# Reordering VectorE's and GpSimd's work in the token mixer of a hybrid encoder layer on eight cores

## The chip, the cores and the metric

The kernel runs on all 8 cores of one Trainium2 chip. Each core computes one block of 128 of the 1024 tokens of the output, and nothing passes between the cores: every core computes for itself what it needs of the other blocks (the first feed-forward layer and the mixer's keys for all 1024 tokens). The metric is device time in microseconds (us) of the slowest core. Below, PE is TensorE, DVE is VectorE, ACT is ScalarE, POOL is GpSimd and SP is the engine whose queue issues the loads.

## The reference

One encoder layer on x of 1024 tokens by 1024 features, in float32:

```python
h = h + 0.5 * rms_norm(swiglu(rms_norm(h, ffn1_norm_pre), ffn1_w1, ffn1_w2), ffn1_norm_post)
u = rms_norm(h, mix_norm_pre)
mix = token_mixer(u, ...)      # z = u @ w_in, split into aq, ak, av, mq, mk, mv, mo, mg, bg
h = h + rms_norm(mix, mix_norm_post)
h = h + 0.5 * rms_norm(swiglu(rms_norm(h, ffn2_norm_pre), ffn2_w1, ffn2_w2), ffn2_norm_post)
gate = sigmoid(rms_norm(h, ple_norm_pre) @ w_ple_gate)
h = h + rms_norm((p @ w_ple_proj) * gate, ple_norm_post)
```

The mixer has two branches. One is windowed attention (8 heads). The other is an mLSTM with 4 heads, forwards and backwards: its queries and keys (mq, mk) go through a depthwise convolution over 5 tokens and a silu, its gates (mg, 16 columns) give log weights that are summed along the tokens in both directions, and its output is normalised and gated by mo. The branches are merged with the gates bg.

## The kernel before

**Split products.** Every float32 product is made of three float32r products: a weight block of 128x1024 in w_raw is split into a high part, w_hi, and a rest, w_lo = w_raw - w_hi, and PE runs hi*hi, hi*lo and lo*hi (lines 461 to 463). ACT makes every high part (L443). The low part is made by DVE (L447), or, for the blocks listed in the tuple POOL_LO_SIG, by POOL (L452). There are four places for split blocks (b % 4): ACT may write the high part of block b only when PE has consumed block b-4, and PE waits for a block's low part.

**The stream of blocks.** SP loads the blocks in a fixed order into a few raw places, each load after the split of the block that was there: queries of the attention (B_AQ, 4 blocks), its keys and values (B_KV, 2), the mLSTM queries (B_MQ, one block a head), the mLSTM gates (B_MG, one), the mLSTM keys (B_MK, one block a head), then 24 blocks of the output gate and the merge gates (B_SIG + 0 to 23; called gate blocks 0 to 23 below), and more behind. POOL makes the low parts of gate blocks 0, 1, 2, 4, 5, 7, 9 and every second one from there.

**The order of the work** is written out by hand: one function per engine calls the steps of every stage in the order in which that engine runs them, and `splits(b)` in such a list makes all splits up to block b. An engine runs its list strictly in that order, and a wait at one step holds everything behind it. Semaphores order the engines among each other.

**The end of the mixer's norms** (about 685 to 718 us). For each of eight token blocks, DVE scales the FFN output (post_norm, L1254), adds it to the residual (mix_add, L1260), scales again (pre_norm, L1266), PE transposes the result (mix_turn, L1313), ACT keeps its high part (mix_keep, L1241) and DVE its rest (mix_rest, L1272). ACT makes the sums of squares that the scalings wait for (square_root, L1228). Blocks are numbered 0 to 7 in the order in which they are made. In project_pe PE runs, for each mLSTM head h, the queries' product of block B_MQ+h and then the transposes of block h+4. The transposes of block 6 go where block 4's result lay and wait for mix_rest of block 4; the gates' product of block B_MG comes behind the transposes of block 7.

**The mLSTM gates and keys** (about 718 to 800 us). PE makes the keys of one head after the other (B_MK+h, 48 products each), and ACT takes each with bias and middle tap out of PSUM (keys_left, L1528). DVE adds the other four taps in convolve_keys: for every tap one large instruction out of PSUM and one small one over the edges of the blocks (both L1557), after four tiny ones (L1542 to L1545). The keys of the fourth head go where the second head's lay, so PE waits there until the second head's convolution is through. Between the convolutions DVE runs the gates' chain on 64 rows: gates_dve_b (a min, two pieces of the forward sum, the backward sum at L1611 and a subtraction at L1613), gates_dve_c (12 steps, ending at L1637), and, when ACT has made the high parts of the results (gates_parts_act, L1646 to L1651), the rests of two of them (gates_parts_dve, L1658 and L1660). These parts are what PE's next stage waits for:

```python
pe.wait_ge(row_dve, ROW_STEPS + 2)
```

**The weights and scores.** In weights_pe PE makes nine groups of exponents' arguments (v = 0 to 8, lines 1680 to 1683) from the parts, with two places for results, so that group v waits for ACT's exponential of group v-2 (L1693). Products of gate blocks 4 to 7 (sig_pe) are put between them; gate blocks 0 to 3 come ahead. Then scores_pe multiplies keys and queries (L1708) when the silu of all four heads' keys is done (key_silu, L1533).

## Time and profile before

| what | us |
|---|---|
| median of 3 runs (slowest core) | 1076.39 |
| lowest and highest of them | 1076.33, 1078.97 |
| the profiled execution's own time | 1077.71 |
| its span, from the first to the last instruction of the slowest core (core 5) | 1075.9 |
| spans of the eight cores in it | 1062.8 to 1075.9 |
| PE busy in that span | 1023.4 (95%) |
| DVE busy | 801.9 (75%) |
| ACT busy | 548.8 (51%) |
| POOL busy | 195.5 (18%) |

All rows are of core 5. The profiled execution was 1.3 us above the median, and 1.8 us of its time lay around the span. In a timeline each row gives the start of an instruction (or of a run of like ones) from the span's start, its duration, engine, line and operation, result and inputs, their count, and in brackets how long the engine stood idle before it and what ended that. Matmul ends are modelled, so PE's pace is read from the distance of two starts; other instructions overlap their neighbours by some tenths of a us at either end in the same way.

### The profile page before, as it was taken

Reading aid. Unit: us, or ns where it says so; the run is one execution under the profiler, and the core shown is the slowest. Engines: PE = TensorE matmul, PEld = TensorE weight load, DVE = VectorE, ACT = ScalarE, POOL = GpSimd, SP = SyncE. Lnnn points to the kernel's source line nnn. Section 1 sums busy time; section 2 is a strip of 40 time slices with the busy share of each in tenths; the row PEclk is TensorE's granted clock in tenths of the full one; section 3 lists DMA queues with packets and bytes.
Section 4 is the critical chain, followed back from the end, with each engine's and each line's share of the span. In section 5 each row is a group of like instructions: output and inputs, shape, how many; then the busy total and the mean of one; then the engine's idle time right before and its main releaser. Section 6 shows DMA issues by size and latency. Waiting matters only on the chain.

```text
span 1075.9 us, 13533 instructions; the slowest of 8 cores (1062.8 to 1075.9 us)
## 1 busy us (share of the span) xinstructions
PE 1023.4 (95%) x4781; PEld 844.2 (78%) x4781; DVE 801.9 (75%) x1074; ACT 548.8 (51%) x851; POOL 195.5 (18%) x164
## 2 busy tenths in 40 slices
PE   4889999999999999999999999999989999999987
PEld 3668888888888888887888888888767789778765
DVE  5867667667766766665778888876977936989887
ACT  5643333333333333344444475755464645788776
POOL 2602112202212220220000000036253423000000
PEclk9899999999999999999999999999989999999999
DMA  7024334243333524389887664794145579999992
GB/s 234 4 69 117 90 98 127 78 112 115 105 82 108 135 71 114 104 255 267 277 255 221 192 212 155 211 256 145 46 118 164 149 175 314 318 324 316 324 332 111
DMA packets 128178, 185.62 MB, mean 173 GB/s; under 512 B 8842, under 2 KB 65216, under 8 KB 128112
## 3 DMA queue, kind: packets, MB, share of 16 engines
q1 hardware_dynamic: 119664, 154.50, 48.8%
q0 software_dynamic: 8448, 30.27, 8.8%
q8 instruction: 38, 0.62, 0.2%
q14 instruction: 28, 0.23, 0.1%
HBM read 159.83 MB, written 24.90 MB: 172 GB/s over the span
## 4 chain that ended last, share of the span: by engine, by line
PE 73%; DVE 13%; DMA 6%; ACT 4%; issue 3%; SPq 0%; DVEq 0%; ACTq 0%
PE acc L461 23%; PE acc L463 23%; PE acc L462 23%; DVE w_lo L447 3%; DMA w_raw<-ffn_w 2%; DVE keys L1557 2%; DMA down_raw<-ffn_w 2%; ACT w_hi L443 1%; DVE item_lo L872 1%; PE acc L1714 1%; DMA x_in<-x 1%; PE acc L1708 1%; PE acc L2250 1%; DMA w_raw<-u_dram 1%; PE acc L764 1%
## 5 line engine op out<-in xcount | busy, mean ns | idle before, releaser
L447 DVE TENSOR_TENSOR w_lo<-w_raw,w_hi 128x1024 fp32r<-128x1024 f32 x134 | 172.1, 1307 | 42.1 <-ACT w_hi L443 40.9
L443 ACT ACTIVATE w_hi<-w_raw 128x1024 fp32r<-128x1024 f32 x150 | 156.5, 1057 | 72.3 <-PE acc L463 37.4
L461 PE MATMUL acc<-S_hi,item_hi 128*128 128x512 f32 x352 | 137.6, 391 | 0.2 <-DVE S_lo L689 0.2
L463 PE MATMUL acc<-S_hi,item_lo 128*128 128x512 f32 x352 | 137.2, 390 | 0.0
L462 PE MATMUL acc<-S_lo,item_hi 128*128 128x512 f32 x352 | 137.2, 390 | 0.0
L461 PE MATMUL acc<-item_hi 128*128 128x512 f32 x308 | 121.1, 393 | 2.2 <-DVE item_lo L872 2.2
L463 PE MATMUL acc<-item_hi,item_lo 128*128 128x512 f32 x308 | 120.6, 391 | 0.0
L462 PE MATMUL acc<-item_lo,item_hi 128*128 128x512 f32 x308 | 120.4, 391 | 0.0
L872 DVE TENSOR_TENSOR item_lo<-item_f,item_hi 128x512 fp32r<-128x512 f32 x88 | 75.9, 862 | 59.2 <-ACT item_hi L857 59.2
L461 PE MATMUL acc<-A_hi,item_hi 128*128 128x512 f32 x264 | 104.7, 397 | 5.2 <-ACT p_x L997 3.8
L857 ACT ACTIVATE item_hi<-down_raw 128x512 fp32r<-128x512 f32 x110 | 67.1, 626 | 77.4 <-PE acc L463 63.8
L462 PE MATMUL acc<-A_lo,item_hi 128*128 128x512 f32 x264 | 104.1, 394 | 0.0
L463 PE MATMUL acc<-A_hi,item_lo 128*128 128x512 f32 x264 | 104.0, 394 | 0.0
L872 DVE TENSOR_TENSOR item_lo<-down_raw,item_hi 128x512 fp32r<-128x512 f32 x110 | 78.3, 730 | 30.5 <-ACT item_hi L857 30.1
L872 DVE TENSOR_TENSOR item_lo<-quarter,item_hi 128x512 fp32r<-128x512 f32 x66 | 60.3, 917 | 23.8 <-ACT item_hi L857 23.8
L461 PEld LDWEIGHTS acc<-S_hi,item_hi 128*128 128x128 f32 x352 | 66.3, 188 | 14.2 <-issue 0.6
L462 PEld LDWEIGHTS acc<-S_lo,item_hi 128*128 128x128 f32 x352 | 66.3, 188 | 13.8
L463 PEld LDWEIGHTS acc<-S_hi,item_lo 128*128 128x128 f32 x352 | 66.2, 188 | 13.8
L857 ACT ACTIVATE item_hi<-item_f 128x512 fp32r<-128x512 f32 x88 | 55.5, 631 | 32.1 <-DVE item_f L893 18.1
L461 PEld LDWEIGHTS acc<-item_hi 128*128 128x128 f32 x308 | 58.2, 189 | 14.7 <-DVE item_lo L872 2.6
L463 PEld LDWEIGHTS acc<-item_hi,item_lo 128*128 128x128 f32 x308 | 58.2, 189 | 12.2
L462 PEld LDWEIGHTS acc<-item_lo,item_hi 128*128 128x128 f32 x308 | 58.3, 189 | 12.1
(364 smaller groups left out, 2092.4 us busy)
## 6 DMA issues: line engine op xcount, KB each, us to landing
w_raw<-ffn_w SPq DMA_DIRECT2D x66, 512.0 KB, 13.9
w_raw<-w_in SPq DMA_DIRECT2D x46, 512.0 KB, 6.1
quarter<-ffn_w SPq DMA_DIRECT2D x88, 256.0 KB, 4.9
down_raw<-ffn_w SPq DMA_DIRECT2D x88, 256.0 KB, 5.5
down_raw<-hid_dram SPq DMA_DIRECT2D x77, 256.0 KB, 4.3
hid_dram<-hid_sum POOLq DMA_DIRECT2D x11, 1024.0 KB, 6.1
hid_dram<-hid_f POOLq DMA_DIRECT2D x11, 512.0 KB, 3.2
x_in<-x SPq DMA_DIRECT2D x8, 512.0 KB, 11.4
```

What stands on the lines that cost most here:

```text
L443: nc.scalar.activation(w_hi[:, b % SPLIT, :], w_raw[raw_slot(b)][:, :], ACT.Copy).then_inc(whi_ready, 1)
L447: nc.vector.tensor_tensor(w_lo[:, b % SPLIT, :], w_raw[raw_slot(b)][:, :], w_hi[:, b % SPLIT, :].bitcast(F32), ALU.subtract).then_inc(wlo_ ...
L461: nc.tensor.matmul(acc, a_hi, b_hi, start=first, stop=False, skip_group_check=more)
L462: nc.tensor.matmul(acc, a_hi, b_lo, start=False, stop=False, skip_group_check=more)
L463: return nc.tensor.matmul(acc, a_lo, b_hi, start=False, stop=last, skip_group_check=more)
L764: mm = nc.tensor.transpose(turn_place(i)[:, k * P:(k + 1) * P], turn_source(x, b)[:, k * P:(k + 1) * P], ident[:, :])
L857: nc.scalar.activation(item_hi[:, m % SLOTS, :], item_source(m), ACT.Copy).then_inc(f1_hi, 1)
L872: nc.vector.tensor_tensor(item_lo[:, m % SLOTS, :], item_source(m), item_hi[:, m % SLOTS, :].bitcast(F32), ALU.subtract).then_inc(f1_lo, 1)
L1557: nc.vector.scalar_tensor_tensor(out=keys[:, h, :, cols], in0=src, scalar=tap(k, MH + h), in1=keys[:, h, :, cols], op0=ALU.mult, op1=ALU.a ...
L1708: mm = nc.tensor.matmul(bank(VB + b)[:, h * P:(h + 1) * P], keys[:, h, b, :], q_feat[:, h, :], start=True, stop=True)
L1714: mm = nc.tensor.matmul(DEN, den_sel[:, v, MH - 1 - h:MH - 1 - h + ROWS], weighed[:, v, h * P:(h + 1) * P], start=(v == 0 and h == 0), sto ...
L2250: return nc.tensor.matmul(late[3][:, cols], src[:, cols], by[:, :], start=first and k % 4 == 0, stop=not first and k % 4 == 3)
```

## The change

Two places of the program are reordered; nothing is computed differently, and one split passes from POOL to DVE.

In the norms, DVE makes the low part of B_MQ+2 ahead of the residual sums of blocks 6 and 7 instead of behind them, and mix_rest of block 4 comes ahead of pre_norm of block 6 instead of behind pre_norm of block 7.

In the gates, the last two steps of gates_dve_b (backward sum and subtraction) become a function of their own, gates_dve_back, which DVE runs behind the second head's convolution. The low part of gate block 4 goes from POOL to DVE. DVE makes the low parts of gate blocks 3 and 4 within the third head's convolution, behind its third and fourth tap. ACT makes the high part of gate block 4 ahead of keys_left of the fourth head. POOL makes the low parts of gate blocks 5 and 7 only when gates_parts_dve is done. PE multiplies gate block 4 ahead of the weights, and block 5 after group 6 instead of group 7.

```diff
-POOL_LO_SIG = tuple(B_SIG + n for n in (0, 1, 2, 4)) + tuple(range(B_SIG + 5, B_UT + SPLIT, 2))
+POOL_LO_SIG = tuple(B_SIG + n for n in (0, 1, 2)) + tuple(range(B_SIG + 5, B_UT + SPLIT, 2))
...
-        def convolve_keys(dve, h):
+        def convolve_keys(dve, h, between=lambda n: None):
...
                                                    in1=keys[:, h, :, cols], op0=ALU.mult, op1=ALU.add
                                                    ).then_inc(conv_step, 1)
+                between(n)
...
                                               R_LF[FW, S - 1:P - 1:-1], R_SUM[FW, 0:1], ALU.add, ALU.add))
+
+        def gates_dve_back(dve):
+            step = row_stepper(dve)
+            own_zero = own_rows[:, 5, 0:1]
             step(nc.vector.tensor_tensor_scan(R_SUM[BW, :], own_zero[BW, :].to_broadcast([32, S]), R_LF[BW, :], 0.0,
                                               ALU.add, ALU.add))
             step(nc.vector.tensor_tensor(R_LI, R_LI, R_LF, ALU.subtract))
...
             pool.dma_start(window[:, :], table("window")).then_inc(window_in, 16)
-            for b in POOL_LO_SIG[3:6]:
+            pool.wait_ge(row_dve, ROW_STEPS + 2)
+            for b in POOL_LO_SIG[3:5]:
                 split_lo_pool(pool, b)
             pool.wait_ge(arg_done, VB)
             pool.dma_start(mlstm_gain[:, :], row("mlstm_norm")).then_inc(mgain_in, 16)
-            for b in POOL_LO_SIG[6:]:
+            for b in POOL_LO_SIG[5:]:
                 split_lo_pool(pool, b)
...
             gates_parts_act(act)
-            splits(B_SIG + 3)
+            splits(B_SIG + 4)
             keys_left(act, 3)
...
             post_norm(dve, 7)
+            splits(B_MQ + 2)
             mix_add(dve, 6)
             mix_add(dve, 7)
-            splits(B_MQ + 2)
+            mix_rest(dve, 4)
             pre_norm(dve, 6)
             splits(B_MQ + 3)
             pre_norm(dve, 7)
-            mix_rest(dve, 4)
             mix_rest(dve, 5)
...
             convolve_keys(dve, 1)
+            gates_dve_back(dve)
             splits(B_SIG)
             dve.wait_ge(tables_in, 16 * 4)
             gates_dve_c(dve)
             assert row_steps[0] == ROW_STEPS
             splits(B_SIG + 2)
-            convolve_keys(dve, 2)
-            splits(B_SIG + 3)
+            convolve_keys(dve, 2, lambda n: splits(B_SIG + 1 + n) if n in (2, 3) else None)
             gates_parts_dve(dve)
...
-            for m in range(4):
+            for m in range(5):
                 sig_pe(pe, m)
 
             def between(v):
-                for m in {4: (4,), 7: (5,), 8: (6, 7)}.get(v, ()):
+                for m in {6: (5,), 8: (6, 7)}.get(v, ()):
                     sig_pe(pe, m)
```

On DVE at the end of the norms, as a piece of the difference (a row is a line of the kernel, an operation, result and inputs; w_raw_107 is at this place the raw block of B_MQ+2, res_more the residuals of blocks 6 and 7, the u_lo row mix_rest of block 4, the two last rows pre_norm of block 6):

```order
 L1254 SCALAR_TENSOR_TENSOR yacc<-yacc,norm_cols,gain_a 128x1024
+L447 TENSOR_TENSOR w_lo<-w_raw_107,w_hi 128x1024
 L1260 TENSOR_TENSOR res_more<-res_more,yacc 128x1024 x2
-L447 TENSOR_TENSOR w_lo<-w_raw_107,w_hi 128x1024
+L1272 TENSOR_TENSOR u_lo<-acc,u_hi 128x8x128
 L1246 RECIPROCAL norm_cols<-norm_cols 128x1
 L1266 SCALAR_TENSOR_TENSOR yacc<-res_more,norm_cols,gain_b 128x1024
```

The split moved ahead of the two sums, and the rest of block 4 from behind two scalings to ahead of them.

On DVE from the third head's convolution to the gates' parts, before (from the split of gate block 3, which follows the convolution, to the first tap of the fourth head):

```order
L447 TENSOR_TENSOR w_lo<-w_raw_107,w_hi 128x1024
L1658 TENSOR_TENSOR gm_r<-row_a,gm_r 64x1152
L1660 TENSOR_TENSOR spread_r<-spread,spread_r 64x512
L1542 TENSOR_TENSOR edges<-acc,pads 128x7x2
L1543 TENSOR_TENSOR edges<-acc,pads 128x2
```

and now (from the third tap of the third head; w_raw_107 and w_raw_108 hold gate blocks 3 and 4):

```order
L1557 SCALAR_TENSOR_TENSOR keys<-acc,vecs,keys 128x8x127
L1557 SCALAR_TENSOR_TENSOR keys<-edges,vecs,keys 128x8
L447 TENSOR_TENSOR w_lo<-w_raw_107,w_hi 128x1024
L1557 SCALAR_TENSOR_TENSOR keys<-acc,vecs,keys 128x8x126
L1557 SCALAR_TENSOR_TENSOR keys<-edges,vecs,keys 128x8x2
L447 TENSOR_TENSOR w_lo<-w_raw_108,w_hi 128x1024
L1663 TENSOR_TENSOR gm_r<-row_a,gm_r 64x1152
L1665 TENSOR_TENSOR spread_r<-spread,spread_r 64x512
```

The split of gate block 3 stands one tap earlier, and that of block 4 is new on DVE, between the last tap and the gates' parts (lines from 1560 on are 5 higher in the changed kernel).

## Rows read from the trace of the kernel before

**Rows 1.** The page: the chain that ended last, shares of the span by engine.

```profile
PE 73%; DVE 13%; DMA 6%; ACT 4%; issue 3%; SPq 0%; DVEq 0%; ACTq 0%
```

**Rows 2.** Waits of PE, 700 to 800 us: total, times, longest.

```profile
PE acc L1680 <- DVE spread_r L1660: 4.5, 1, 4.5
PE acc L1313 <- DVE u_lo L1272: 2.3, 1, 2.3
PE acc L461 <- DVE keys L1557: 1.6, 1, 1.6
```

**Rows 3.** Timeline of DVE at the end of the norms.

```profile
703.93 2.36 DVE L1260 TENSOR_TENSOR res_more<-res_more,yacc 128x1024 f32<-128x1024 f32 x2
...
710.35 1.28 DVE L1266 SCALAR_TENSOR_TENSOR yacc<-res_more,norm_cols,gain_b 128x1024 f32<-128x1024 f32 x1
711.55 2.35 DVE L1272 TENSOR_TENSOR u_lo<-acc,u_hi 128x1024 fp32r<-128x1024 f32 x2
```

**Rows 4.** Timeline of PE there: block 6's transposes, head 3's queries, the gates.

```profile
712.92 1.06 PE L1313 MATMUL acc<-ident,yacc 128*128 128x128 f32 x8 [2.28 <-DVE u_lo L1272]
713.74 0.37 PE L461 MATMUL acc<-u_hi,w_hi 128*128 128x260 f32 x1
...
717.51 0.48 PE L461 MATMUL acc<-u_hi,w_hi 128*128 128x512 f32 x1
```

**Rows 5.** Timeline of ACT up to the first head's keys.

```profile
707.94 1.05 ACT L443 ACTIVATE w_hi<-w_raw 128x1024 fp32r<-128x1024 f32 x1
...
726.94 1.06 ACT L443 ACTIVATE w_hi<-w_raw 128x1024 fp32r<-128x1024 f32 x1 [6.00 <-DMA w_raw<-w_in]
728.71 1.11 ACT L1573 ACTIVATE row_a<-acc,gate_bias 64x1024 f32<-64x1024 f32 x1 [0.70 <-PE acc L463]
...
740.40 1.21 ACT L1528 ACTIVATE keys<-acc,vecs 128x1024 f32<-128x1024 f32 x1 [1.52 <-PE acc L463]
```

**Rows 6.** Timeline of DVE from the first head's convolution to the scores.

```profile
743.24 1.82 DVE L1557 SCALAR_TENSOR_TENSOR keys<-edges,vecs,keys 128x16 f32<-128x16 f32 x1
...
753.38 2.28 DVE L1611 TENSOR_TENSOR_SCAN row_c<-own_rows,row_b 32x1024 f32<-32x1024 f32 x1
755.70 1.22 DVE L1613 TENSOR_TENSOR row_a<-row_a,row_b 64x1024 f32<-64x1024 f32 x1
...
774.52 0.23 DVE L1557 SCALAR_TENSOR_TENSOR keys<-edges,vecs,keys 128x16 f32<-128x16 f32 x1
...
780.27 3.43 DVE L1658 TENSOR_TENSOR gm_r<-row_a,gm_r 64x1152 fp32r<-64x1152 f32 x1
783.62 2.82 DVE L1660 TENSOR_TENSOR spread_r<-spread,spread_r 64x512 fp32r<-64x512 f32 x1
...
792.57 1.22 DVE L447 TENSOR_TENSOR w_lo<-w_raw,w_hi 128x1024 fp32r<-128x1024 f32 x1
800.46 1.89 DVE L1726 SCALAR_TENSOR_TENSOR weighed<-acc,weighed 128x512 f32<-128x512 f32 x3 [6.66 <-PE acc L1708]
```

**Rows 7.** Timeline of POOL there.

```profile
779.57 6.33 POOL L452 TENSOR_TENSOR w_lo<-w_raw,w_hi 128x1024 fp32r<-128x1024 f32 x2 [3.81 <-ACT w_hi L443]
795.21 2.40 POOL L452 TENSOR_TENSOR w_lo<-w_raw,w_hi 128x1024 fp32r<-128x1024 f32 x1 [9.31 <-ACT w_hi L443]
```

**Rows 8.** Timeline of PE: the weights' first product and the scores' first.

```profile
786.50 0.79 PE L1680 MATMUL acc<-heads_r,gm_r 128*128 128x512 f32 x1 [4.54 <-DVE spread_r L1660]
...
799.37 0.83 PE L1708 MATMUL acc<-q_feat,keys 128*128 128x128 f32 x6
```

**Rows 9.** Timeline of ACT: the ninth exponential and the fourth head's silu.

```profile
796.83 0.60 ACT L1693 ACTIVATE weighed<-acc 128x512 f32<-128x512 f32 x1 [0.73 <-PE acc L1681]
...
798.74 1.06 ACT L1533 ACTIVATE keys<-keys 128x1024 f32<-128x1024 f32 x1
```

**Rows 10.** One stretch: us, PE busy (instructions), granted clock, DMA share, GB/s.

```profile
786.50:790.70 4.20, 4.20 (x9) 0.50 0.43 125
```

**Rows 11.** Stretch of the later stages: PE, PEld, DVE, ACT, POOL, clock, DMA.

```profile
895.00:910.00 15.00, 15.00 (x103) 13.95 (x103) 10.91 (x11) 9.11 (x12) 6.45 (x2) 1.00 1.01 325
```

## The prediction

> **What bounds the kernel now.** I read the chain that ended last first: it lies 73% on PE and 13% on DVE [rows 1], so a us saved counts where PE stands still and DVE is what it waits for. The list of PE's waits in the mixer names such places [rows 2]: 4.5 us in front of the weights (L1680) for the gates' parts, 2.3 us in front of block 6's transposes (L1313) for a mix_rest, and 1.6 us in front of the fourth head's keys for a convolution. Then I read the timelines there, of DVE and PE for the norms [rows 3, 4], of ACT for what could hold the keys [rows 5], of DVE and POOL for the gates [rows 6, 7], of PE and ACT for the weights [rows 8, 9]. What the reader is to see: between 743 and 786 us [rows 6] DVE stands on the path with hardly a pause, and 6.2 us of it are two subtractions (L1658, L1660) that should be short.
>
> A difference of 0.3%, 3.2 us here, is about what a measurement of this kernel can tell from no change.
>
> **1. The norms: 2.0 us.** Block 6's transposes wait for mix_rest of block 4, which starts at 711.55 [rows 3], and run at 712.92 after 2.28 us idle [rows 4]. From the end of post_norm of block 7 (703.93) I lay DVE's steps in the new order, a split or sum at 1.14 us (two sums fill 2.36 with their overlap [rows 3]), a rest at 1.18 (two in 2.35), a scaling with its reciprocal at about 1.4 (1.28 and a small step, less the overlap): split to 705.1, sums to 707.3, rest of block 4 to 708.5, pre_norm of block 6 to 709.9. PE gets to the transposes at about 710 and finds both done, so the 2.28 us go. What is late next: the sums are one split later, so ACT's squares are, and behind them the high part of B_MQ+3, which started at 707.94 [rows 5]; it is now ready at about 710.1 and the low part at 711.3. Head 3's queries start at 711.4 instead of 713.74 [rows 4]. Behind it on DVE lie pre_norm of block 7 (712.7), two rests (715.0) and the gates' small split (0.5), so the gates' product starts at about 715.5 instead of 717.51: 2.0 us are left. The spills of blocks 6 and 7 on POOL, and what POOL does behind them, come about 1 us later; PE uses POOL's copies only with gate block 0, behind all four heads' keys.
>
> Does it reach DVE's chain? That begins with keys_left of the first head at 740.40, which had waited 1.52 us for PE [rows 5]. ACT's own queue allows 1.52 + 0.70 = 2.2 us from its row at 726.94 on, even if the load which that row waited for lands no earlier. So 2.0 us pass. Range 1.4 to 2.3.
>
> **2. The convolution ahead of the backward sum: nothing by itself.** The two steps moved cost 2.28 and 1.22 us [rows 6], 3.5 in all, so the second head is through 3.5 us earlier and PE's 1.6 us in front of the fourth head's keys [rows 2] go. But DVE runs both pieces either way, and the gates' chain ends when it did. What hides the gain is DVE; what it buys is that the fourth head's product ends earlier against DVE, so that ACT may write the high parts of gate blocks 3 and 4 in time for DVE (they need the places of the block before them by four). By my walk the high part of block 3 is ready 4.5 us after the gates' chain ends, and DVE comes to it after four tiny steps and three taps, 4.8 us. That is tight, with 0.3 us to spare.
>
> **3. The gates' parts: 2.9 us.** L1658 takes 3.43 and L1660 2.82 us, from 780.27 to 786.44 with their overlap 6.2 [rows 6], while POOL makes two splits from 779.57, 6.33 us long where one alone takes 2.40 [rows 7]. The engines take turns: DVE's first subtraction ends after POOL's first split, DVE's second when POOL's second has ended. A free subtraction of 64x1024 in SBUF is the row of 1.22 us [rows 6]; by elements L1658 would take 1.37 and L1660 0.7, together 2.05. With POOL held until they are done, 4.15 us go. Gate block 4's split now costs DVE 1.22 ahead of them (as at 792.57). Net 2.9 us.
>
> POOL's three earlier splits (gate blocks 0 to 2) are not held back. They meet other DVE steps than before, since the two convolutions' places change. Such a meeting is priced by the small tap at 743.24, 1.82 us where the same shape took 0.23 at 774.52 [rows 6], so a loss of 1.6; a split that meets nothing costs nothing, one met at its start 2.4 [rows 7]. At half of that for a meeting by chance, three cost 3.6 us before as after, so this term is 0, between a gain and a loss of 3.6; as the three will hardly all go one way, I take a gain of 2 to a loss of 2 for the range.
>
> **4. The weights: 0.8 us.** The stage starts 786.50 - 2.0 - 2.9 = 781.6. Before, it took 12.87 us to the scores at 799.37 [rows 8]. Its first 4.2 us had a granted clock of 0.50 [rows 10], the 1.2 GHz level, after the 4.54 us idle. Now the idle before it is under 1 us and two shorter ones lie around gate blocks 3 and 4, so I expect 2.4 GHz. That helps little, since ACT's nine exponentials of 0.60 us [rows 9], with two high parts of 1.05 [rows 5] between them, then set the pace. Gate block 4's product is gone from the stage (6 matmuls, 1.4 us). But gate block 6's low part stays on DVE behind the fourth head's convolution, which took 786.5 to 792.57 [rows 6], 6.1 us: 8.2 us into the stage at best. Block 7's is POOL's, after ACT's sixth exponential, by my walk from 7 us on for 2.4 [rows 7]; they can meet. If they do and DVE is first, block 7's product ends 12.1 us in; unmet, 11.0. The silu of the fourth head's keys, which ends 3.0 us behind the start of the ninth exponential [rows 9], is through at about 11.3 and hides behind either. I take 12.1: 0.8 us. Range 0 to 1.9.
>
> TensorE's clock is where a rule speaks against this term: the Trainium skill, TensorE: Matmul & The Clock Gate, section What's actually happening, says that the throttled clock is the default and that activity releases it. By it the stretch before the weights, in which PE still stands idle about half the time, could leave the stage at 1.2 GHz as before, and then this term is near its lower end, 0. No row shows PE half idle there.
>
> **Behind it: all of it passes on.** The scores, attention and value stages wait on one another by semaphores, with no fixed time in them; from about 895 us the loads run at a DMA share of 1.01, 325 GB/s [rows 11], and they start when places come free, so they start earlier too. POOL holds one split fewer, and the queue of SP only follows the splits.
>
> **The sum.** 2.0 + 0 + 2.9 + 0 + 0.8 = 5.7 us. The profiled execution of 1077.7 becomes 1072.0; it was 1.3 above the median, and from the median of 1076.4 the prediction is **1070.7**.
>
> **The rivals.**
>
> *A. The meetings move instead of going (0.18).* Held back, POOL's splits of gate blocks 5 and 7 now meet the fourth head's convolution and the split of gate block 6. For it: the small taps and that split are of the kind that waited. Against: DVE stood idle for 6.66 us behind that split [rows 6], so it has room, and the large taps read PSUM. If block 6's split loses to POOL's it ends 10.6 us into the stage and block 7's product 13.3 in, 0.4 longer than before instead of 0.8 shorter; with another 1.5 lost to the three early splits 5.7 - 1.2 - 1.5 = 3.0 us are left, 1073.4. The Trainium skill, SBUF: State Buffer, section Who interferes with whom, has the rule: a DVE instruction with two SBUF inputs and a GpSimd one that reads SBUF exclude each other for the whole instruction, and the order of issue decides who waits. By that rule what is saved at L1658 is paid by whatever stands at the new place.
>
> *B. More than counted (0.11).* The stage runs at 2.4 GHz without a meeting (1.9 instead of 0.8) and two of the three early splits fall beside large taps (1.6 more): 8.4 us, 1068.0.
>
> *C. Swallowed later (0.06).* If the last stage is set by the loads and their stream does not start earlier, the gain ends as waits for loads there: 1076. The loads run full from 895 us on [rows 11]; against it, what frees their places lies behind the scores and moves with them.
>
> *D. Slower (0.03).* DVE's list now has two waits for ACT's high parts ahead of the gates' parts, and the high part of gate block 4 needs PE to be done with gate block 0, which comes behind the fourth head's keys. Whatever delays those keys now holds DVE, the parts and the weights, one us for one. The slack: this high part is wanted 7.4 us after the end of the gates' chain and ready at 5.4. Only if the fourth head's product ended over 5 us after that end would it cost anything (by my walk it ends with it), and some 14 after for 1080. Nothing in the profile makes it so late.
>
> That the change does not do what it says can be left out: the order of the instructions shows every move.
>
> **How the numbers follow.** My forecast has 0.62, with A 0.18, B 0.11, C 0.06 and D 0.03. The likeliest gives 1070.7. Range: the bounds of the terms (1.4 + 2.9 - 2 + 0 = 2.3 us and 2.3 + 2.9 + 2 + 1.9 = 9.1 us) give 1067.3 to 1074.1, which takes in A and B; C and D are outside, with 0.1 of sizes beyond them. Faster by over 3.2 us (below 1073.2): my forecast with nearly all of it, B, and half of A, 0.80. Within 3.2 us: half of A, most of C and a bit of the forecast, 0.16. Slower: 0.04.
>
> **What would show it.** In the profile after: PE's wait in front of L1313 gone and the gates' product some 2 us earlier; the first head's keys_left near 738.4; no wait of PE for a convolution; L1658 and L1660 (there 5 lines on) at about 1.4 and 0.7 us; PE's wait before the weights under 1 us and a granted clock of 1.00 in them; the weights' start near 781.6 and the scores' near 793.7 on a core that starts like this one. The prediction is wrong if L1658 and L1660 stay long, if DVE waits in the third head's convolution for ACT, or if the scores come 5 us earlier and the end does not.

## The result and the profile after

The changed kernel took 1072.79 us (median of 7 runs), the kernel before 1078.97 us on the same chip (7 runs). The ratio is **0.9959 [0.9943, 0.9975]**, some 4.4 us less [2.7 to 6.1]. Laid on the 1076.39 us of the forecast, that is 1072.0 [1070.3 to 1073.7]; 1070.7 was forecast. The ratio leaves out the runs in which TensorE's clock on a die was held down and its cores took longer (three of the seven of each kernel, which is why the two medians differ by more than 4.4 us), and as the clock was held down in all runs from the fifth experiment on (0.85 to 0.97 on average in the profiled ones, 0.99 in those above), these are compared only with runs on the same chip, and by the cores of one die where the two dies differ.

The profiled execution took 1072.34 us, its span on core 1, the slowest, 1070.5. PE's waits between 700 and 800 us on that core, which answer to [rows 2] (total, times, longest):

```profile
PE acc L461 <- DVE w_lo L447: 5.0, 2, 4.6
PE acc L1685 <- ACT weighed L1698: 0.7, 1, 0.7
PE acc L461 <- POOL w_lo L452: 0.6, 1, 0.6
```

The three waits of [rows 2] are gone, as forecast. The wait for a split of DVE was there before, ahead of gate block 3 as now, but shorter (core 5 of the kernel before, the line of its list of waits and the row):

```profile
PE acc L461 <- DVE w_lo L447: 1.6, 2, 1.4
780.29 0.50 PE L461 MATMUL acc<-w_hi,own_hi 128*128 128x512 f32 x1 [1.35 <-DVE w_lo L447]
```

That it would grow to 4.6 us was not forecast. In all, PE's waits in this stretch fall from 10.2 to 6.3 us. Where they stand shows PE's timeline in the change (rows left out between them):

```profile
709.18 0.39 PE L461 MATMUL acc<-u_hi,w_hi 128*128 128x260 f32 x1 [0.34 <-DVE w_lo L447]
...
713.25 0.50 PE L461 MATMUL acc<-u_hi,w_hi 128*128 128x512 f32 x1
...
777.49 0.79 PE L461 MATMUL acc<-w_hi,own_hi 128*128 128x512 f32 x1 [4.62 <-DVE w_lo L447]
...
781.93 0.50 PE L1685 MATMUL acc<-heads_r,gm_r 128*128 128x512 f32 x1
...
792.18 0.50 PE L461 MATMUL acc<-w_hi,own_hi 128*128 128x512 f32 x1 [0.59 <-POOL w_lo L452]
...
793.68 1.95 PE L1713 MATMUL acc<-q_feat,keys 128*128 128x128 f32 x16
```

The reader is to see, against [rows 4, 8]: head 3's queries wait 0.34 us where block 6's transposes had waited 2.28; PE now stands idle ahead of gate block 3 (777.49) and no longer ahead of the weights (781.93). That the weights and scores start so near the 781.6 and 793.7 of the forecast is chance: core 1 came to post_norm of block 7 at 700.48, core 5 of the kernel before at 702.73. With these 2.25 us added the weights are 2.6 us and the scores 2.2 us later than forecast. DVE on the same core, at the places of [rows 6]:

```profile
739.28 1.27 DVE L1557 SCALAR_TENSOR_TENSOR keys<-acc,vecs,keys 128x1016 f32<-128x1016 f32 x1
740.48 2.12 DVE L1557 SCALAR_TENSOR_TENSOR keys<-edges,vecs,keys 128x8 f32<-128x8 f32 x1
742.63 1.28 DVE L1557 SCALAR_TENSOR_TENSOR keys<-acc,vecs,keys 128x1016 f32<-128x1016 f32 x1
743.82 0.22 DVE L1557 SCALAR_TENSOR_TENSOR keys<-edges,vecs,keys 128x8 f32<-128x8 f32 x1
...
752.51 2.08 DVE L1557 SCALAR_TENSOR_TENSOR keys<-edges,vecs,keys 128x8 f32<-128x8 f32 x1
...
761.09 3.30 DVE L1622 TENSOR_TENSOR row_d<-row_c,row_a 64x1024 f32<-64x1024 f32 x1
...
779.92 1.35 DVE L1663 TENSOR_TENSOR gm_r<-row_a,gm_r 64x1152 fp32r<-64x1152 f32 x1
781.20 0.68 DVE L1665 TENSOR_TENSOR spread_r<-spread,spread_r 64x512 fp32r<-64x512 f32 x1
...
783.51 0.88 DVE L1557 SCALAR_TENSOR_TENSOR keys<-edges,vecs,keys 128x16 f32<-128x16 f32 x1
```

and POOL beside it, which answers to [rows 7]:

```profile
740.16 2.40 POOL L452 TENSOR_TENSOR w_lo<-w_raw,w_hi 128x1024 fp32r<-128x1024 f32 x1
752.16 2.39 POOL L452 TENSOR_TENSOR w_lo<-w_raw,w_hi 128x1024 fp32r<-128x1024 f32 x1 [9.61 <-ACT w_hi L443]
760.71 2.61 POOL L452 TENSOR_TENSOR w_lo<-w_raw,w_hi 128x1024 fp32r<-128x1024 f32 x1 [6.15 <-ACT w_hi L443]
...
781.97 2.39 POOL L452 TENSOR_TENSOR w_lo<-w_raw,w_hi 128x1024 fp32r<-128x1024 f32 x1 [12.28 <-DVE spread_r L1665]
788.94 3.19 POOL L452 TENSOR_TENSOR w_lo<-w_raw,w_hi 128x1024 fp32r<-128x1024 f32 x1 [4.58 <-ACT w_hi L443]
```

The kernel before, core 5, at the same places (the small tap that met the first split is in [rows 6], 743.24):

```profile
742.63 2.40 POOL L452 TENSOR_TENSOR w_lo<-w_raw,w_hi 128x1024 fp32r<-128x1024 f32 x1 [1.59 <-ACT w_hi L443]
756.40 2.77 POOL L452 TENSOR_TENSOR w_lo<-w_raw,w_hi 128x1024 fp32r<-128x1024 f32 x1 [11.38 <-ACT w_hi L443]
766.78 2.39 POOL L452 TENSOR_TENSOR w_lo<-w_raw,w_hi 128x1024 fp32r<-128x1024 f32 x1 [7.60 <-ACT w_hi L443]
...
758.55 0.66 DVE L1557 SCALAR_TENSOR_TENSOR keys<-edges,vecs,keys 128x16 f32<-128x16 f32 x1
766.82 1.08 DVE L1624 TENSOR_REDUCE own_rows<-row_b 64x1 f32<-64x896 f32 x1
767.93 1.52 DVE L1626 TENSOR_TENSOR_SCAN own_rows<-row_d,own_rows 32x128 f32<-32x128 f32 x1
```

Read DVE and POOL together. The gates' parts take 1.35 and 0.68 us where they took 3.43 and 2.82: POOL starts gate block 5 only at 781.97. But each of POOL's three earlier splits begins while DVE is at, or just ahead of, an instruction with two inputs in SBUF, and that instruction gets through only when the split has ended: the small tap of 740.48 lasts to 742.60, POOL's split to 742.56; the subtraction of 761.09 ends 1.07 us behind the split of 760.71. The three lose 1.9 + 1.85 + 2.1 = 5.85 us (small taps take 0.22, the subtraction 1.21 undisturbed).

Stage by stage, medians over the eight cores (from the start of a mark to the start of the next, read from every core's timeline to about 0.1 us; the four columns on the right are runs 1 to 4 below, on another chip):

| stage, us | before | change | norms alone | gates alone | low parts on DVE | no hold |
|---|---|---|---|---|---|---|
| norms: last FFN sum (L1133) to the last of block 7's transposes | 32.35 | 29.35 | 29.25 | 33.00 | 28.65 | 28.40 |
| to keys_left of the first head | 22.90 | 23.20 | 23.20 | 22.90 | 23.20 | 23.25 |
| gates' chain: to its last step (L1637) | 31.80 | 34.70 | 31.95 | 34.70 | 30.75 | 34.70 |
| to the weights | 14.30 | 11.50 | 14.30 | 11.80 | 13.85 | 13.20 |
| to the scores | 12.80 | 11.30 | 13.05 | 11.10 | 11.70 | 11.40 |

The differences of the change are -3.0, +0.3, +2.9, -2.8 and -1.5: together -4.1 us, which is what the ratio says within its interval.

### The profile page after: what moved, and what is told of

Its sections match the earlier page's. It is cut to its first block, busy times and chain, and to the rows that moved or that the text cites. A ratio compares the mean times of both kernels' runs of the same rounds, so it can differ in the third digit from the quotient of the medians.

```text
span 1070.5 us, 13535 instructions; the slowest of 8 cores (1058.7 to 1070.5 us)
## 1 busy us (share of the span) xinstructions
PE 1023.8 (96%) x4781; PEld 843.1 (79%) x4781; DVE 801.9 (75%) x1075; ACT 549.1 (51%) x851; POOL 191.9 (18%) x163
## 4 chain that ended last, share of the span: by engine, by line
PE 73%; DVE 13%; DMA 6%; ACT 4%; issue 3%; POOL 0%; SPq 0%; DVEq 0%; ACTq 0%
PE acc L461 23%; PE acc L462 23%; PE acc L463 23%; DVE w_lo L447 4%; DMA w_raw<-ffn_w 3%; DVE keys L1557 2%; DMA w_raw<-w_ple_gate 2%; ACT w_hi L443 2%; DMA x_in<-x 1%; PE acc L1719 1%; PE acc L1713 1%; DMA w_raw<-w_in 1%; PE acc L2255 1%; ACT junk L1228 1%; PE acc L764 0%
## 5 line engine op out<-in xcount | busy, mean ns | idle before, releaser
L857 ACT ACTIVATE item_hi<-quarter 128x512 fp32r<-128x512 f32 x66 | 41.3, 629 | 51.9 <-PE acc L463 51.9
L463 PEld LDWEIGHTS acc<-item_hi,item_lo 128*128 128x128 f32 x308 | 57.8, 188 | 12.2
```

What stands on the lines that cost most here:

```text
L463: return nc.tensor.matmul(acc, a_lo, b_hi, start=False, stop=last, skip_group_check=more)
L857: nc.scalar.activation(item_hi[:, m % SLOTS, :], item_source(m), ACT.Copy).then_inc(f1_hi, 1)
```

## The experiments

The theory after the result: the chain is longer because POOL's splits of gate blocks 0 to 2, which only the change's order moves, hold DVE. Its rivals: the low parts of DVE on the way to the weights, or their places, bound the stretch; or the gain is given back behind the scores.

**1. The norms alone** (the kernel before with these lines) and **2. the gates alone** (the change without them).

```diff
+            splits(B_MQ + 2)
             mix_add(dve, 6)
             mix_add(dve, 7)
-            splits(B_MQ + 2)
+            mix_rest(dve, 4)
...
-            mix_rest(dve, 4)
```

> The kernel before with the reordering of the norms alone (the low part of B_MQ+2 ahead of the residual sums, mix_rest of block 4 ahead of pre_norm of block 6). My theory, in which the two places are independent: the wait in front of block 6's transposes goes, the first head's keys come 2.0 to 2.7 us earlier, everything behind keeps its length, and the whole is 2.0 to 2.7 us shorter (ratio 0.9975 to 0.998). Rival, that the gain of the norms is taken back in the gates because DVE's chain then meets POOL's splits elsewhere: the stretch from the first head's keys to the gates' parts grows by 1 to 3 us and the whole moves by less than 1 us.

> The changed kernel with the norms in the old order. My theory: the stretch from the end of the gates' chain to the weights is 2.8 us shorter than before, the weights 1.5 us, and the stretch from the first head's keys to the end of the gates' chain is longer by what POOL's three early splits cost more there, 2 to 3 us: 1.3 to 2.3 us shorter in all (ratio 0.998 to 0.999). Rival, that the longer chain in the changed kernel comes from the earlier start that the norms give it: the chain keeps its 31.8 us and the whole is 4 us shorter (0.996).

Measured: 0.9979 [0.9967, 0.9991] and 0.9999 [0.9987, 1.0011], so -2.3 us [-3.6 to -1.0] and -0.1 [-1.4 to +1.2]. The two together give -2.4, by the middles less than the change, within the intervals. What follows: the norms' term holds, and the gates' part, forecast at 3.7 us, is worth little: the columns above, 2.9 us of longer chain against 2.5 and 1.7 of shorter stages, give -1.3, at the edge of the interval, and the 1.3 to 2.3 us that were expected of run 2 did not show in the whole. The rival of run 2 is out: with the norms as before the chain is as long, 34.70 us.

**3. Low parts of gate blocks 0 to 2 made by DVE.** POOL then has no split before the gates' parts.

```diff
-POOL_LO_SIG = tuple(B_SIG + n for n in (0, 1, 2)) + tuple(range(B_SIG + 5, B_UT + SPLIT, 2))
+POOL_LO_SIG = tuple(range(B_SIG + 5, B_UT + SPLIT, 2))
...
-            for b in POOL_LO_SIG[:3]:
-                split_lo_pool(pool, b)
...
```

> The changed kernel with the low parts of gate blocks 0, 1 and 2 made by DVE (block 0 behind the second head's convolution and the backward sum, 1 and 2 behind the gates' chain) instead of by POOL. My theory, that the 2.9 us by which DVE's chain from the first head's keys to the weights grew are meetings with POOL's three splits (5.9 us in all): without them the steps at 740, 752 and 761 us take their free 0.23, 0.23 and 1.21 us, three splits of 1.14 to 1.22 come on, and the weights start 2.2 to 2.4 us earlier than in the changed kernel, the whole 2 us earlier (ratio to before 0.994). Rival, that the order of the convolution and the backward sum lengthened the chain: nothing is won by it and three splits are added, so 3.5 us later than the changed kernel.

Measured: 0.9952 [0.9937, 0.9967]; the chain 30.75 us instead of 34.70. On its slowest core (5) the small taps and the subtraction at the places shown above:

```profile
741.60 0.90 DVE L1557 SCALAR_TENSOR_TENSOR keys<-edges,vecs,keys 128x16 f32<-128x16 f32 x1
...
752.53 0.23 DVE L1557 SCALAR_TENSOR_TENSOR keys<-edges,vecs,keys 128x16 f32<-128x16 f32 x1
...
761.86 1.21 DVE L1622 TENSOR_TENSOR row_d<-row_c,row_a 64x1024 f32<-64x1024 f32 x1
```

Without POOL's splits the same instructions are short; what is left (0.90 instead of 0.23) stands beside a POOL copy. The chain fell by 4.0 us although one split (1.1) was added to it and DVE now waits 0.1 to 0.8 us for the second head's keys. Two more splits stand on the way to the weights (13.85 instead of 11.50), so the whole gains little over the change: 0.8 us by the middles, within the intervals, where 2 were expected. By the chain, this is the run that shows the cause.

**4. No hold.** POOL's wait for the gates' parts taken away, all else as in the change.

```diff
-            pool.wait_ge(row_dve, ROW_STEPS + 2)
```

> The changed kernel without POOL's wait for the gates' parts. My theory: POOL makes gate block 5's low part as soon as its high part is there, at about 779 us, and meets DVE's split of block 4 or the first of the two gates' parts; the weights start 1.2 to 2.4 us later than in the changed kernel and the whole is as much longer. Rival, that moving block 4 from POOL to DVE alone freed the parts: no change.

Measured: 0.9974 [0.9961, 0.9988], the stage to the weights 13.20 us instead of 11.50. On core 4 POOL's split of gate block 5 (782.55, 2.98 us) and DVE's first part (783.32, 3.42 us) meet. The hold is worth 1.7 us; the third term stands.

**5 and 6. Large taps first**: in each convolution the four large taps ahead of the four small ones, so that a split of POOL has PSUM readers beside it; in 6 (second diff) POOL also holds gate block 2's split until the chain is done.

```diff
-                for cols, src in parts:
...
+                cols, src = parts[0]
...
+            for n, (k, (cols, src)) in enumerate(small):
...
```

```diff
-            for b in POOL_LO_SIG[:3]:
+            for b in POOL_LO_SIG[:2]:
...
+            pool.wait_ge(row_dve, ROW_STEPS)
+            split_lo_pool(pool, POOL_LO_SIG[2])
```

> The changed kernel with the taps of each convolution in another order: first the four large instructions out of PSUM, then the four small ones over the edges (in the third head, gate block 3's split behind the large ones, block 4's behind the small ones). The work is the same. My theory, that POOL's splits of gate blocks 0 and 1 cost the chain 1.9 us each because they meet a small tap (two inputs in SBUF): they now lie beside large taps and cost nothing, the stretch from the first head's keys to the end of the gates' chain is 34.7 - 3.7 = 31.0 us with up to 1.6 less or 0.5 more by where block 2's split falls, and the whole is 3 to 4 us shorter than the changed kernel (ratio to before 0.992 to 0.993). Rival, that a large tap beside a POOL split is slowed as well: the stretch stays at 34 us or more and the whole within 1 us of the changed kernel.

> As the run with the large taps first, and POOL also holds gate block 2's split until the gates' chain has ended, so that it lies beside the third head's large taps. My theory: the last of the three meetings goes too, the stretch to the end of the gates' chain is 28.9 us, the one from there to the weights stays at 11.5, and the whole is 5 to 6 us shorter than the changed kernel (ratio to before 0.990 to 0.991). PE gets block 2 some 2 us later, ahead of a wait of 4.6 us that it has anyway. Rival: PE's idle time, which grows with the earlier end of its keys or not, now bounds the weights, and no more than the gain of the run before is left.

Measured: no ratio; chains of 34.15 and 32.10 us, weights 12.30 and 11.60 behind them, where chains of 31.0 and 28.9 were expected. On cores 4 to 7 (clock 0.95) the medians are 1092.5 us before, 1090.3 in run 5 and 1086.9 in run 6. In both the meetings in the first two convolutions are all but gone (four large taps in 5.20 us, four small ones in 1.05 and 1.43), but DVE then reaches the second head before its keys are there. DVE's waits of that kind in run 6, core 4:

```profile
752.72 0.17 DVE L1542 TENSOR_TENSOR edges<-acc,pads 128x14 f32<-128x14 f32 x1 [1.30 <-ACT keys L1528]
...
764.71 0.17 DVE L1542 TENSOR_TENSOR edges<-acc,pads 128x14 f32<-128x14 f32 x1 [1.35 <-ACT keys L1528]
```

The second is new. In run 5 gate block 2's split still met a step of the chain (a subtraction of 64x128, 2.42 us instead of 0.28). So part of what the change loses by meetings would be a wait for PE in its order anyway: 0.1 to 0.8 us at full clock (run 3), 0.6 to 2.0 at the lower clock of runs 5 and 6.

**7. Scan first**: the backward sum ahead of the second head's convolution again. **8. Gate block 4's product** (second diff) behind group 4 of the weights, as before.

```diff
+            gates_dve_back(dve)
             convolve_keys(dve, 1)
-            gates_dve_back(dve)
```

```diff
-            for m in range(5):
+            for m in range(4):
...
-                for m in {6: (5,), 8: (6, 7)}.get(v, ()):
+                for m in {4: (4,), 6: (5,), 8: (6, 7)}.get(v, ()):
```

> The changed kernel with the second head's convolution back behind the backward sum and the subtraction. My prediction held this move for worth nothing by itself. My theory now, that it moved DVE's steps under POOL's splits: the stretch from the first head's keys to the end of the gates' chain falls from 34.7 to about 32 us, PE waits some 2 us again in front of the fourth head's keys without it counting, and the whole is 2 to 2.7 us shorter than the changed kernel (ratio to before 0.9935). Rival, that the move was needed for ACT to have gate block 3's high part in time: DVE waits in the third head's convolution and the stretch from the end of the gates' chain to the weights grows by as much as the other falls.

> The changed kernel with PE's product of gate block 4 back behind group 4 of the weights (its low part stays with DVE ahead of the gates' parts). Theory A, that the stretch from the weights to the scores fell from 12.8 to 11.3 us because this product left it: the stretch grows by 1.0 to 1.4 us and the whole with it. Theory B, that it fell because the weights' first products now run at 2.4 GHz: gate block 3 alone stands between PE's idle time and the weights, the clock is still low when they begin, and the stretch grows by 0.5 to 1.5 us with a granted clock near 0.5 in its first us. If neither matters, since ACT's exponentials set the pace, the stretch stays within 0.3 us.

Measured: no ratio (medians of cores 4 to 7: 1087.3 and 1090.0 us). In 7 the chain is 32.35 us and the weights 11.10 behind it, so the old order costs nothing in the third convolution. In 8 the scores start 12.2 us behind the weights (11.75 in run 7 and on most cores of two later runs of the change). Of its theories B came out. On seven cores the weights' first 2 us had a granted clock of 0.50 to 0.78 (0.79 to 1.00 in the change), and the stage took 12.2 to 12.8 us; on core 2 the clock was 1.00, and the stage took 11.75 us although the product stood behind group 4 there too. The first 4.2 us of the weights on cores 4 and 2 (us; PE, PEld, DVE, ACT and POOL busy, with counts; granted clock, DMA share, GB/s):

```profile
797.78:801.98 4.20, 4.20 (x11) 2.78 (x12) 4.09 (x9) 2.07 (x4) 2.38 (x1) 0.59 0.46 135
814.38:818.58 4.20, 4.11 (x15) 2.54 (x16) 4.09 (x9) 2.92 (x5) 2.39 (x1) 1.00 0.40 114
```

Gate block 4's new place is worth about half a us, and by the clock.

**9 to 12. Beside the change on one chip.** Run 9: scan first, large taps first, gate block 2 held. Runs 10 and 11 repeat 7 and 6, run 12 is the change.

> The change, with three things put together: the backward sum again ahead of the second head's convolution, in each convolution the four large taps ahead of the four small ones, and POOL's split of gate block 2 held until the gates' chain is done. Theory 1 (what the change lost ahead of the gates are meetings of POOL's splits of gate blocks 0 to 2 with small taps and 64-row steps, and nothing else): the gates' chain ends about 29 us behind the first head's keys_left instead of 34.7, the DVE waits nothing in the third convolution, the weights start about 11.5 us later as in the change, and the whole is 5 to 6 us under the change, 9 to 10 under the kernel before: a ratio near 0.991. Theory 2 (the low parts of gate blocks 0 to 4 bound the stretch through their places): with the second head's convolution later the fourth head's keys wait again, the high parts of gate blocks 3 and 4 come too late, the DVE waits for them by 2 to 4 us, and the ratio stays at that of the change, 0.996.

> The change with the backward sum again ahead of the second head's convolution, and nothing else. Theory 1: the order of these two pieces decides whether POOL's splits of gate blocks 1 and 2 stand beside small taps; with the old order the chain is 32 to 32.5 us long (34.7 in the change), the weights come as soon behind it, and the ratio is near 0.9935. Theory 2 (the second head's convolution has to be early so that the high parts of gate blocks 3 and 4 are in time): what the chain gains the DVE loses as waits in the third convolution, and the ratio stays near 0.996.

> The change with its own order of convolution and backward sum, in each convolution the four large taps ahead of the four small ones, and POOL's split of gate block 2 held until the gates' chain is done. Theory 1: the meetings go, but the DVE comes to the second head's keys before PE has made them, as they need 12 us from keys_left of the first head on; so 1 to 2 of the 5.8 us come back as a wait for keys_left, the chain is 30 to 31 us long, and the ratio is near 0.9925. Theory 2 (the meetings only hide that wait in the change and cost nothing by themselves): the chain stays at 33 us or more, and the ratio at 0.995 or above.

> The changed kernel itself, on the chip of the three others. Expected 0.9945 to 0.9975 of the kernel before, the chain of the gates 34.7 us behind the first head's keys_left, and the weights 11.5 us behind its end.

Measured on cores 4 to 7 (clock 0.92; median over the runs of the median core): before 1121.8, change 1116.2, run 10 1114.0, run 11 1113.1, run 9 1112.5 us; chains over the eight cores, in the order change, 10, 11, 9, 34.85, 32.90, 32.10 and 29.80 us. The order is Theory 1's, the sizes are smaller (2.2, 3.1 and 3.7 us under the change, where 5 to 6 were expected of run 9). On cores 0 to 3 (clock 0.88) the three are 2.5, 1.6 and 1.7 us under the change. And run 9's weights start 13.6 us behind its chain (12.9 on cores 4 to 7). In its third convolution (core 4) DVE's split of gate block 3 meets POOL's of block 2, which stood behind POOL's wait for the fourth head's keys:

```profile
811.67 2.51 DVE L447 TENSOR_TENSOR w_lo<-w_raw,w_hi 128x1024 fp32r<-128x1024 f32 x1
```

```profile
810.68 2.41 POOL L452 TENSOR_TENSOR w_lo<-w_raw,w_hi 128x1024 fp32r<-128x1024 f32 x1
```

**13 to 15. The held split put right.** Run 13 is run 9 with gate block 2's split ahead of that wait (the diff is against run 9); 14 is scan first again, 15 the change.

```diff
+            pool.wait_ge(row_dve, ROW_STEPS)
+            split_lo_pool(pool, POOL_LO_SIG[2])
             pool.wait_ge(*consumed(B_MK + MH - 1))
             pool.dma_start(window[:, :], table("window")).then_inc(window_in, 16)
-            pool.wait_ge(row_dve, ROW_STEPS)
-            split_lo_pool(pool, POOL_LO_SIG[2])
```

> As the ninth run (backward sum ahead of the second head's convolution, large taps ahead of small ones, POOL's split of gate block 2 behind the gates' chain), but with that split ahead of POOL's wait for the fourth head's keys, so that it stands beside the third head's large taps. Theory 1 (only where POOL's splits stand decides): the chain is 29.0 to 29.8 us long as in the ninth run, no split or small tap of the DVE in the third convolution is longer than 1.3 us, the weights start 11.5 to 12 us behind the chain instead of 13.6, and the whole is 5 us or more under the change, a ratio near 0.991. Theory 2 (the high parts of gate blocks 3 and 4 then come too late): the DVE waits in the third convolution, the weights start 13 us or more behind the chain, a ratio of 0.993 or above.

> The change with the backward sum again ahead of the second head's convolution, and nothing else. Theory 1: the chain is 32 to 33 us long (34.7 in the change), the weights start 11.1 us behind it, and the whole is 2 to 3 us under the change: a ratio near 0.9935. Theory 2 (the time is given back behind the weights): the scores come 2 us earlier and the end does not, a ratio of 0.996.

> The changed kernel itself, on the chip of the two others: 0.9945 to 0.9975 of the kernel before, chain 34.7 us, weights 11.5 us behind its end.

Measured on cores 0 to 3 (clock 0.97): before 1082.0 (11 runs, 1079.2 to 1086.0), change 1078.2 (8, 1074.8 to 1080.1), run 14 1076.2 (11, 1072.2 to 1077.6), run 13 1072.8 us (8, 1071.2 to 1075.7). POOL's three splits and DVE at those places in run 13, core 2:

```profile
748.87 2.38 POOL L452 TENSOR_TENSOR w_lo<-w_raw,w_hi 128x1024 fp32r<-128x1024 f32 x1
763.53 2.42 POOL L452 TENSOR_TENSOR w_lo<-w_raw,w_hi 128x1024 fp32r<-128x1024 f32 x1 [12.28 <-ACT w_hi L443]
776.46 2.42 POOL L452 TENSOR_TENSOR w_lo<-w_raw,w_hi 128x1024 fp32r<-128x1024 f32 x1 [10.52 <-DVE spread L1650]
```

```profile
747.60 5.19 DVE L1558 SCALAR_TENSOR_TENSOR keys<-acc,vecs,keys 128x1008 f32<-128x1008 f32 x4
752.83 1.05 DVE L1565 SCALAR_TENSOR_TENSOR keys<-edges,vecs,keys 128x16 f32<-128x16 f32 x4
...
761.83 5.20 DVE L1558 SCALAR_TENSOR_TENSOR keys<-acc,vecs,keys 128x1008 f32<-128x1008 f32 x4
767.06 1.05 DVE L1565 SCALAR_TENSOR_TENSOR keys<-edges,vecs,keys 128x16 f32<-128x16 f32 x4
...
776.83 5.20 DVE L1558 SCALAR_TENSOR_TENSOR keys<-acc,vecs,keys 128x1008 f32<-128x1008 f32 x4
```

All three splits lie beside large taps, take 2.4 us as when alone, and no tap is longer for them (four large ones 5.20 us in each convolution). On that die the weights start 11.6 us behind a chain of 29.8. On the other (clock 0.85) they start 13.9 behind it, with DVE waiting 1.0 to 1.3 us for gate block 3's high part in the third convolution, as Theory 2 has it, and runs 13 and 14 are only 2.2 and 1.8 us under the change.

**16 and 17. Runs 13 and 7 once more**, for a ratio of the whole.

> The thirteenth run's kernel again. On the one die of its chip that ran near full clock its cores were 9.2 us under the kernel before. Theory 1: the chain 29 to 29.8 us, the weights 11.6 us behind it, the whole 8 to 10 us under the kernel before, a ratio of 0.991 to 0.9925. Theory 2 (the slowest core does not follow the median of a die): a ratio of 0.9945 or above.

> The change with the backward sum again ahead of the second head's convolution. Theory 1: chain 32 to 33 us, weights 11.1 us behind it, the whole about 6 us under the kernel before, a ratio near 0.9945, between the change (0.996) and the run beside it. Theory 2: 0.996.

Measured: 0.9926 [0.9898, 0.9954] and 0.9937 [0.9917, 0.9957], both dies at 0.87 to 0.88 of the clock. By the middles both are under the change's 0.9959, but the intervals overlap with its own; that run 13 beats the change rests on the die of run 13, where the ranges overlap only between 1074.8 and 1075.7. At this clock run 16's weights start 13.1 us behind the chain, DVE waits 0.1 to 1.4 us for gate block 3's high part, and from 700 to 860 us PE waits 0.7 us in all on the slowest core (0.6 to 2.7 on the others): PE itself is then nearly the bound, and shortening DVE pays less.

## Why the forecast was right in direction and too large

- **Term 1, the norms, 2.0 us: right on the core whose rows were read, too small over the eight.** The wait went as walked: from post_norm of block 7 to the gates' product core 5 took 14.8 us before, and the cores take 12.8 in the change (13.3 on one). But on four cores of the kernel before TensorE's clock fell after the same 2.28 us idle, and block 6's transposes and head 3's queries took 6.1 us instead of 4.6. By the stages the term is 2.7 (3.0 less the 0.3 behind them), above the range of 1.4 to 2.3; alone 2.3 [1.0 to 3.6]. That stretch before, on cores 2 and 5 (columns as in run 8):

```profile
711.76:717.00 5.24, 5.24 (x31) 5.24 (x32) 2.61 (x6) 1.25 (x3) 1.14 (x3) 0.67 1.03 290
712.92:717.51 4.59, 4.59 (x40) 4.59 (x41) 2.62 (x6) 1.25 (x3) 1.14 (x3) 1.00 1.04 262
```
- **Term 2, the convolution ahead of the backward sum, "nothing by itself": the two steps only change places, as said, and PE's wait for the convolution is gone.** DVE never waited for a high part in the third convolution; nor did it with the old order (run 7), so what the move was to buy was not needed there. Only with the shorter chains of runs 9, 13 and 16 and a lower clock did it wait.
- **The step that failed is the one on POOL's three earlier splits:** "At half of that for a meeting by chance, three cost 3.6 us before as after, so this term is 0". It measured +2.9 us by the stage and 5.85 - 3.1 = +2.75 by the rows, outside the range of 2 that it was given. Before, the three met a small tap (1.59), a small tap (0.43) and a scan (1.05): 3.1. After, 5.85. These meetings are not chance: the kernel before has the same three on all eight cores, and they could be read from its trace. Gate blocks 1 and 2 start when ACT's high part is there, and that follows the silu and the keys of the heads. Counted from the first head's keys_left, the second head's convolution starts at 13.3 instead of 16.55 us; gate block 2's split comes at 24.55 instead of 26.4, just ahead of a 64x1024 subtraction, and block 1's, at 16.0 in both, meets a small tap at the split's start instead of near its end. Gate block 0's comes at 4.0 instead of 2.2, since POOL's copies ahead of it did not move with the norms; but in run 2, where it is at 2.2 again, the three cost 5.8 us too. On two cores of the change (6 and 7, chains of 33.2 us) they cost 4.4. Nor is half a split a fair price: a large tap shields at most its own 1.27 us, the small one behind it waits out the rest.

The accounts close. The chain less its meetings is nearly one length in four kernels (each row of one core):

| | chain, us | lost to POOL | rest |
|---|---|---|---|
| before (core 5) | 31.80 | 1.59 + 0.43 + 1.05 | 28.7 |
| change (core 1) | 34.70 | 1.9 + 1.85 + 2.1 | 28.85 |
| scan first (run 14, core 2) | 32.65 | 1.7 + 1.2 + 1.05 | 28.7 |
| low parts on DVE (run 3, core 5) | 30.75 | 0.65, and a wait of 0.15 for keys and a split of 1.1 | 28.85 |
| run 13 (core 2) | 29.75 | none | 29.75 |

Run 13's 0.9 us more are its order of taps: two convolutions of 6.6 us each (761.41 to 768.03 for the second on core 2), where the change's take 6.1 without a meeting (737.40 to 745.41, less 1.9).

- **Term 3, the gates' parts, 2.9 us: right.** The two took 1.35 and 0.68, and the stage to the weights is 2.8 shorter; without the hold 1.7 of it go again (run 4).
- **Term 4, the weights, 0.8 us: mis-sized, 1.5 measured,** within its range of 0 to 1.9. The walk put block 6's low part 8.2 us into the stage; its rows [rows 6] give 792.57 + 1.22 - 786.50 = 7.3, and with that the same walk ends at 11.2 instead of 12.1, where 11.3 was measured (median). The clock came back, as forecast, but not for the reason forecast: PE's idle time ahead of gate block 3 is one of 4.62 us, not a shorter one, and gate blocks 3 and 4 then take up the time at the lower clock (last section). Block 6's low part (788.67, 1.22 us) and block 7's split (788.94, 3.19) did meet, but POOL waited, and PE only 0.59 us for it. In the old place gate block 4's product costs about half a us, by the clock (run 8).
- **What passes on:** all of it. In the change the stages behind the scores are as long as before within 0.4 us (medians of the eight cores, which differ by 6 to 8 us among each other); the loads did not swallow the gain (rival C). Rival D's wait did not occur. Rival A was half right: nothing was lost at the new place of blocks 5 and 7 beyond a small tap (0.88 instead of 0.23), but its other half, a loss by the early three, came at 2.9 instead of 1.5.

In sum 2.7 + 0 - 2.9 + 2.8 + 1.5 = 4.1 against the 5.7 forecast. The mechanism of the norms and of the hold was right; the shortfall is the term set to nothing. That the total came as near as it did is luck in part: terms 1 and 4 gave 0.7 us more each than they were sized at. That the 2.9 us, when saved, reach the end was not measured at full clock: it rests on one die each of two chips, at clocks of 0.92 and 0.97 (2.0 to 2.2 us for the order alone, 5.4 for all three splits put beside large taps), and on ratios whose intervals are too wide to show it alone.

## What to carry to other kernels

A step that is moved moves every engine that is released behind it: where two engines exclude each other, walk the second engine's start times through the new order, instead of giving the meetings a mean price. A wait that holds the helper engine until a critical piece is done is cheap; so is placing its work beside instructions that read PSUM, and reordering many small instructions behind the large ones makes such a place. A wait of PE should be read on several cores before it is priced: the same 2.28 us cost 2.0 us on some and 3.5 on others here, by the clock behind it. A gain in one stage should be checked against the stage ahead of it, since the whole time shows only their difference.

## What the runs showed of the hardware that was not expected

- DVE's large taps (one input in PSUM, one in SBUF) run beside a POOL split at no cost (5.20 us for four with it, run 13, and without, the third convolution of run 5), while a small tap of 0.22 us, with two inputs in SBUF, waits for the end of the split, up to 2.2 us more. A reduction with one SBUF input (1.08 us beside a split at 766.78, before) was not held either. POOL waits in turn when DVE is first: its split of 2.40 us took 2.61 and 3.19 there. The Trainium skill, SBUF: State Buffer, section Who interferes with whom, has this rule of exclusion for the whole instruction; the traces agree. Rival A had the rule too; what was not expected are the sizes.
- TensorE's clock recovered while PE still had the gate blocks to do. The stretches from gate block 3 on, in the change on core 1 (us, PE, PEld, DVE, ACT and POOL busy, granted clock, DMA share, GB/s):

```profile
777.50:780.20 2.70, 2.70 (x6) 2.00 (x7) 2.67 (x4) 2.68 (x4) 0.00 (x0) 0.50 0.58 168
780.20:781.90 1.70, 1.70 (x7) 1.10 (x6) 1.68 (x2) 1.43 (x2) 0.00 (x0) 0.88 0.60 139
782.00:790.00 8.00, 7.19 (x27) 4.33 (x27) 7.74 (x13) 6.52 (x11) 3.42 (x2) 1.00 0.35 108
```

After 4.62 us idle the clock is at 0.50, the 1.2 GHz level, for gate block 3, then rises, and the weights run at 1.00, 2.4 GHz, where before they began at 0.50 [rows 10]. Over the eight cores the weights' first 2 us have 0.79 to 1.00 in the change, 0.50 to 0.68 before. On three cores gate block 4's product is still at the lower clock, and the weights start 11.9 us behind the chain instead of 11.1 to 11.6; but the scores start 22.8 to 23.2 us behind the chain on all eight. The idle time did not shrink, it moved ahead of work that DVE's parts, and the work ahead of the scores, hide: so the 4.6 us wait shown at the top cost little or nothing of its own.
